# Four layers on one core: the last output unit of each stage computed in two token pieces, with the norm, the weight splits and the modulation groups reordered around it

### What does this kernel compute?

```python
def rms_norm(x, g):
    xf = x.astype(jnp.float32)
    y = xf * lax.rsqrt(jnp.mean(xf * xf, axis=-1, keepdims=True) + EPS)
    return (y * g.astype(jnp.float32)).astype(x.dtype)
...
        # first block, two layers (the context rows are left out here)
        h = rms_norm(x, g_mix[li]) * (1.0 + m_lat[1]) + m_lat[0]
        p = h @ w_in[li]
        ...
        x = x + m_lat[2] * (y @ w_out[li])
        h = rms_norm(x, g_ffn[li]) * (1.0 + m_lat[4]) + m_lat[3]
        x = x + m_lat[5] * conv_ffn(h, ffn_up[li], ffn_conv[li], ffn_conv_b[li], ffn_down[li])
...
        # second block, two layers
        h = h + mixed @ w_out[l]
        h = h + conv_glu_ffn(rms_norm_2(h, norm_ffn[l]), ffn_up[l], ffn_conv[l], ffn_down[l])
    return rms_norm_2(h, norm_final)
```

### What does the change do?

The last output unit of each stage (`jj == 7`) is computed in two token pieces, 256 and 256 (512 and 256 in layer 0), each with its own end signal. Residual, square, sum and root are done for each piece, and the norm that follows runs through all eight blocks of piece 0 and then of piece 1; the first pair of the next stage is computed piece by piece. The sums of piece 0 stand between the products of piece 1, those of piece 1 between the products of the first pair. On ScalarE the square of unit 7 now stands ahead of the weight splits of later views, or behind those of the next stage's first two views, which move to the end of the stage before. One view's low part moves from GpSimd to VectorE. `tensor_keep` is dropped at these places. In layer 0 one modulation group moves from before the first pair to between its two pieces. The last norm and the output go in two pieces too, with five output transfers in place of one.

```diff
         def segs_of(L):
-            return [(XL, 0, 512, 0), (XC, 512, 256, 1)] if L == 0 else [(XL, 0, 512, 0)]
+            return wide_of(0) if L == 0 else [(XL[:, :, 256 * i:256 * i + 256], 256 * i, 256, 0) for i in range(2)]
...
+        def tensor_sum_seven(e, w, tag, L, i, total, *ready):
+            _, c, n, _ = segs_of(L)[i]
+            w.wait_ge(sq_g.at(tag, "sum", 6), *ready)
+            e.matmul(bank(6 + i)[:, 0:n], C("ones"), total[:, c:c + n], start=True, stop=False)
+
+        def tensor_sum_last(e, w, tag, L, i, buf):
+            _, c, n, _ = segs_of(L)[i]
+            w.wait_ge(sq_a.at(tag, 7, i))
+            e.matmul(bank(6 + i)[:, 0:n], C("ones"), buf[:, c:c + n], start=False, stop=True).then_inc(*sum_mm.up(tag, 7, i))
...
+        def scalar_two_pieces(high, root, last_square):
+            root(0)
+            for k in range(8):
+                high(k, 0)
+                if k == 1:
+                    last_square()
+                if k == 4:
+                    root(1)
...
+        def tensor_fed_pieces(e, w, L, n, outs, operands, after, order=None):
+            _, wh, wl = weights_of(L, n)
+            order = order or list(range(VIEWS[L][n][2]))
+            w.wait_ge(whi_a.at(L, n), low_ready(L, n))
+            for i, out in enumerate(outs):
+                for at, k in enumerate(order):
+                    h, lo = operands(k, i)
+                    for x, (ww, t) in enumerate(((wh, h), (wh, lo), (wl, h))):
+                        mm = e.matmul(out, ww[:, k, :], t, start=at == 0 and x == 0, stop=at == len(order) - 1 and x == 2)
+                    if k == order[-1]:
+                        mm.then_inc(*(fed.up(L, n) if i else fed.up(L, n, "first")))
+                    after(i, at)
+
+        def tensor_fed_two_pieces(e, w, L, n, outs, operands, high_ready, low_ready_, before, after):
+            ws = [weights_of(L, n + j)[1:] for j in range(2)]
+            K = VIEWS[L][n][2]
+            for i in range(2):
+                before(i)
+                for k in range(K):
+                    h, lo, c = operands(k, i)
+                    m = h.shape[1]
+                    w.wait_ge(*high_ready(k, i))
+                    for j in range(2):
+                        w.wait_ge(whi_a.at(L, n + j))
+                        e.matmul(outs[j][:, c:c + m], ws[j][0][:, k, :], h, start=k == 0, stop=False)
+                    w.wait_ge(*low_ready_(k, i))
+                    for j in range(2):
+                        e.matmul(outs[j][:, c:c + m], ws[j][0][:, k, :], lo, start=False, stop=False)
+                        w.wait_ge(low_ready(L, n + j))
+                        mm = e.matmul(outs[j][:, c:c + m], ws[j][1][:, k, :], h, start=False, stop=k == K - 1)
+                        if i and k == K - 1:
+                            mm.then_inc(*fed.up(L, n + j))
+                    after(i, k)
+
+        def tensor_end(e, w, L, tag, total, last, *ready):
+            def after(i, at):
+                if (i, at) == (1, 0):
+                    for x in range(2):
+                        tensor_sum_seven(e, w, tag, L, x, total, *ready)
+                if (i, at) == (1, 2):
+                    tensor_sum_last(e, w, tag, L, 0, last)
+            return after
...
         def low_by_vector(L, n):
             if L < 2:
-                return n < 3 or n % 3 == 0
-            return n < 13 or n >= F_GATE + 8 and n % 3 == 0 or F_OUT - 8 <= n < F_OUT + 2
+                return n < 3 or n % 3 == 0 or n == 10
+            return n == F_UP + 2 or n < 13 or n >= F_GATE + 8 and n % 3 == 0 or F_OUT - 8 <= n < F_OUT + 2
...
         def vector_ffn_norm(e, w, L):
-            for k in range(9):
-                if k < 8:
-                    plain(k)
-                if k:
-                    low(k - 1)
+            for i in range(2):
+                for k in range(9):
+                    if k < 8:
+                        plain(k, i)
+                    if k:
+                        low(k - 1, i)
+                    if (i, k) == (0, 1):
+                        vector_out_residual(e, w, L, 7, 1)
+            vector_feed(e, w, L, first_up(L) + 2)
...
         def scalar_ffn_norm(e, w, L):
-            scalar_inverse_root(e, w, (L, "ffn"), segs_of(L), lambda i: f_root(L, i))
+            scalar_two_pieces(high, lambda i: scalar_root(e, w, (L, "ffn"), i, f_root(L, i)),
+                              lambda: scalar_last_square(e, w, (L, "ffn"), L, 1, last_square_out(L), res_v.at(L, "out", 7, 1)))
+            scalar_feed(e, w, L, first_up(L) + 2)
             for k in range(8):
+                high(k, 1)
...
         def tensor_ffn(e, w, L, beside):
                     if x == 0:
-                        next(beside, None)
-                        for j in range(2) if L == 0 else (0,):
-                            free("up", 0, j)
-                        tensor_keep(e, w, 2 * (TURN[L]["up", 0, 0] % 3), 5 if L else 2)
-                        tensor_fed_two(e, w, L, n, [ffn_psum(L, "up", 0, j) for j in range(2)], pieces, lambda k: f_high(L, k),
-                                       lambda k: f_low(L, k))
+                        def before(i):
+                            if i:
+                                next(beside, None)
+                            w.wait_ge(res_v.at(L, "out", 6, len(wide_of(L)) - 1))
+                            if L == 0:
+                                w.wait_ge(res_v.at(0, "out", 7, i))
+
+                        def after(i, k):
+                            if (i, k) == (0, 2):
+                                tensor_sum_last(e, w, (L, "ffn"), L, 1, last_square_out(L))
...
         def scalar_ffn(e, w, L, beside):
+                            for v in range(2) if L < 3 else ():
+                                if L == 0:
+                                    scalar_proj_feed(e, w, 1, v)
+                                else:
+                                    scalar_feed(e, w, L + 1, v)
+                            scalar_last_square(e, w, tag, L, 0, last_square_f(L), last_square_free(L), res_v.at(L, "ffn", 7, 0))
...
+        def vector_norm_out(e, w, tag):
+            for i in range(2):
+                c = 256 * i
+                for k in range(8):
+                    w.wait_ge(norm_a.at("inv", tag, i), (in_vec, 16))
+                    e.scalar_tensor_tensor(out=HL[:, k, c:c + 256], in0=XL[:, k, c:c + 256], scalar=vc("norm_final_2", k), in1=final_root(i),
+                                           op0=MUL, op1=MUL).then_inc(*u_v.up(tag, k, i))
+                    if (i, k) == (0, 1):
+                        vector_ffn_residual(e, w, 3, 7, 1)
...
         def sync_program(e):
-            w.wait_ge(u_v.at((4, "out"), 7, 0))
-            e.dma_start(d["out"], HL[:, :, :]).then_inc(out_sem, 16)
-            w.wait_ge((out_sem, 16))
+            parts = [(0, 0, 4), (0, 4, 8), (1, 0, 4), (1, 4, 6), (1, 6, 8)]
+            for i, a, b in parts:
+                c = 256 * i
+                w.wait_ge(u_v.at((4, "out"), b - 1, i))
+                e.dma_start(d["out"][:, a:b, c:c + 256], HL[:, a:b, c:c + 256]).then_inc(out_sem, 16)
+            w.wait_ge((out_sem, 16 * len(parts)))
```

### Where does the old version spend its time?

How to read it: one execution, slowest core, us unless ns; L and a number is a source line. 1 busy time by engine, 2 the same in 40 slices (tenths; PEclk the granted TensorE clock), 3 DMA queues, 4 the chain that set the end, 5 groups by cost and what they waited for, 6 DMA issues and landing times.

```text
span 3921.5 us, 60347 instructions
## 1 busy us (share of the span) xinstructions
PE 3790.9 (97%) x25728; PEld 3018.0 (77%) x25728; DVE 1768.3 (45%) x2717; ACT 1469.4 (37%) x2362; POOL 1164.8 (30%) x665
## 2 busy tenths in 40 slices
PE   8989999999999999999999999999999999999998
PEld 6866778888887678887667788788876777887886
DVE  3366433333355643435856423444368463234333
ACT  3246332322334643332453233433335433334333
POOL 0010222222301033342332236433423322363333
PEclk9999999999999999999999999999999999999999
DMA  5113133321213122222111022222221101222222
GB/s 220 65 51 130 65 125 107 113 78 64 71 57 121 44 92 96 100 75 86 60 39 40 34 86 104 93 92 97 86 81 54 47 32 39 97 102 86 97 95 78
DMA packets 60202, 323.50 MB, mean 82 GB/s; under 512 B 6048, under 2 KB 6176, under 8 KB 34080
## 3 DMA queue, kind: packets, MB, share of 16 engines
q1 hardware_dynamic: 59936, 319.65, 23.1%
HBM read 317.53 MB, written 2.10 MB: 82 GB/s over the span
## 4 chain that ended last, share of the span: by engine, by line
PE 87%; DVE 7%; ACT 3%; issue 1%; DMA 1%; SPq 0%; POOL 0%; DVEq 0%; ACTq 0%; POOLq 0%
PE ps L1606 54%; PE ps L1617 4%; PE ps L762 4%; PE ps L793 3%; PE ps L2670 3%; PE ps L1105 2%; PE ps L2299 2%; PE ps L3172 1%; PE ps L1140 1%; PE ps L2745 1%; PE ps L2767 1%; PE ps L1120 1%; PE ps L2765 1%; PE ps L2287 1%; PE ps L1152 1%
## 5 line engine op out<-in xcount | busy, mean ns | idle before, releaser
L1578 POOL TENSOR_TENSOR PWL<-ring,PWH 128x1024 fp32r<-128x1024 f32 (+2 forms) x114 | 261.0, 2289 | 641.8 <-ACT PWH L1564 641.8
L1992 DVE SCALAR_TENSOR_TENSOR ftmp<-ps,vec,ftmp 128x511 f32<-128x511 f32 (+2 forms) x440 | 301.7, 695 | 326.5 <-ACT ftmp L1946 208.6
L1578 POOL TENSOR_TENSOR WL<-ring,WH 128x1024 fp32r<-128x1024 f32 (+3 forms) x102 | 227.3, 2229 | 602.3 <-ACT WH L1564 602.3
L1564 ACT ACTIVATE PWH<-ring 128x1024 fp32r<-128x1024 f32 (+2 forms) x216 | 211.9, 983 | 448.8 <-PE ps L1606 405.5
L1564 ACT ACTIVATE WH<-ring 128x1024 fp32r<-128x1024 f32 (+3 forms) x160 | 158.8, 993 | 535.4 <-PE ps L1606 505.4
L1606 PE MATMUL ps<-FH,WH 128*128 128x512 f32 x1008 | 306.4, 358 | 0.0
L1606 PE MATMUL ps<-FL,WH 128*128 128x512 f32 x1008 | 304.5, 356 | 0.0
L1606 PE MATMUL ps<-FH,WL 128*128 128x512 f32 x1008 | 304.4, 356 | 0.0
L1578 POOL TENSOR_TENSOR PW3L<-ring,PW3H 128x1024 fp32r<-128x1024 f32 (+2 forms) x90 | 204.6, 2274 | 274.5 <-ACT PW3H L1564 274.3
L1571 DVE TENSOR_TENSOR PWL<-ring,PWH 128x1024 fp32r<-128x1024 f32 (+2 forms) x102 | 125.4, 1231 | 344.5 <-ACT PWH L1564 344.3
L2015 POOL TENSOR_TENSOR ftmp<-ftmp 128x512 f32<-128x512 f32 (+1 forms) x88 | 126.0, 1432 | 227.9 <-DVE ftmp L1992 227.5
(11 more groups left out here) (625 smaller groups left out, 9764.6 us busy)
## 6 DMA issues: line engine op xcount, KB each, us to landing
ring<-in_wup SPq DMA_DIRECT2D x88, 1024.0 KB, 4.8
ring<-in_wgate SPq DMA_DIRECT2D x24, 1024.0 KB, 4.8
ring<-in_wada SPq DMA_DIRECT2D x22, 1024.0 KB, 4.8
ring<-in_wdown SPq DMA_DIRECT2D x24, 896.0 KB, 4.6
adab<-in_wada SPq DMA_DIRECT2D x40, 512.0 KB, 5.8
ring<-in_win SPq DMA_DIRECT2D x18, 1024.0 KB, 4.8
ring<-in_wout SPq DMA_DIRECT2D x16, 1024.0 KB, 4.8
ring<-in_wdown SPq DMA_DIRECT2D x12, 1024.0 KB, 4.9
```

The lines of the kernel that those rows point to most:

```text
L1564: e.activation(wh, view, ACT.Copy).then_inc(*whi_a.up(L, n))
L1578: e.tensor_tensor(wl, view, wh.bitcast(F32), SUB).then_inc(*wlo_g.up(L, n))
L1992: e.scalar_tensor_tensor(out=dst, in0=src, scalar=conv_cols(L, ch, a), in1=dst, op0=MUL, op1=ADD).then_inc(*(ffn_v.up(L, "tap", x, j, c) i ...
```

### How long did it take before?

| | before |
|---|---|
| median of 3 runs | 3927.28 us |
| profiled execution, its own time | 3923.47 us |
| its span | 3921.5 us |
| TensorE (PE) busy | 3790.9 us, 97% |
| VectorE (DVE) busy | 1768.3 us, 45% |
| ScalarE (ACT) busy | 1469.4 us, 37% |
| GpSimd (POOL) busy | 1164.8 us, 30% |
| mean granted TensorE clock | 0.994 |
| chain that ended last: PE, DVE, ACT | 87%, 7%, 3% of the span |

### What was predicted before the run?

The prediction took TensorE to bound the kernel, idle at seams between stages. Gains of 16.5 us (512-token seams), 9 (768-token seams) and 6.5 (tail) sum to 32 us, giving 3895 us, range 3884 to 3910.

### Did it help?

About level: a run takes 0.24% less time than it did.

After the change the median is 3915.39 us in 8 runs (3910.17 to 3925.68), against 3928.69 us in 8 runs of the kernel before. The ratio is 0.9976 with a 95% interval of 0.9965 to 0.9986: faster, by 0.24%, where 0.8% was forecast. The two medians lie 13.3 us apart, 0.34%; the ratio stands for 9.4 us. By the ratio the change is within 0.3%, an outcome to which the prediction gave a chance of 0.07. The profiled execution has a span of 3911.5 us, 10.0 less than before; its mean granted TensorE clock is 0.992. The profiled execution of the kernel before, 3923.47 us, was one of its faster ones, so the two traces differ by less than the medians.

The account below looks back on a forecast made before the run.

Parts of the forecast that it names:

- the closed gap: At a 512-token seam, TensorE ends at about 3.7 us, the first new operand comes at 3.5; the 5.72 us gap nearly closes.
- the new pace: In the first pair after a 512-token seam, VectorE needs 33 half steps, 13.2 us, where the pair took 11.5 before.
- the end of the pair: At a 512-token seam, counted from the first half's end, the pair ends near 16.8 us instead of 20.1.
- five seams of 512 tokens: Stage ends where a sum of squares must finish before the next product: 3.3 us gain each, 16.5 in all.
- the first operand: At a 512-token seam, the first new operand is ready 3.5 us after the end of the first half.
- the row's length: VectorE's norm work at a 512-token seam: 33 half-wide steps, 13.2 us, with a vector step at 0.40 us.
- The seams with 768 tokens: Two seams in the first layer, which keep a wide first half: 4.5 us gain each, 9 in all.
- The tail: After the last product: scaling starts earlier and most of the output leaves before the last step, 6.5 us gain.
- The strongest way to the other side: Half-wide vector steps of 0.6 us outlast the closed gap by 3 us at seven seams; near 3945 us; slower 0.03.

### Why was the prediction right or wrong?

- **The direction, the closed gap and the new pace: right.** The forecast was that running the norm on half of the tokens while TensorE computes the other half closes the gap of 5.7 us at a stage's end, and that VectorE's half-wide steps then pace the first pair of the next stage. At layer 2's mixer end (layers are counted from 0) TensorE now waits 0.27 us for the first product of the pair. The kernel got faster, 3928.69 to 3915.39 us by the medians.
- **The main cause of the small gain is VectorE.** Its row of norm steps (scaling 0.40, subtraction 0.34 or 0.40 us, sixteen of each and one residual) lasts 13.6 us at layer 2's mixer end, waits included, and paces the first pair, for which TensorE needed 11.5 us before and takes 14.0 now. With the subtractions cut to 8 columns in three layers the three pairs got 5.4 us shorter, and the kernel took 3906.41 us, 19.2 less than the kernel before measured beside it. In layer 1, two pieces of 256 cost VectorE 0.80 us where one of 512 cost 0.66, while TensorE's products cost the same in halves: an engine that had slack became the bound.
- **The size: wrong, and the step that failed is the end of the pair.** The prediction took 3.3 us for each of five seams of 512 tokens; they gave 0.55 to 1.6, 6.3 instead of 16.5. Counted from the end of the last unit's first half, it let the pair end at 16.8 us, where VectorE's row ends (3.5 for the first operand and 13.2 for 33 steps), and so gave almost nothing to what stands behind the row. At layer 2's mixer end the row ran from 3.3 to 17.0 us, close to the forecast, but the third view of weights, the one behind the pair, started at 18.3: 1.4 us pass behind the row (2484.36 to 2485.73), most of the 1.7 us by which this seam missed. In that time VectorE subtracts for the third view's low part, 1.23 us, and TensorE finishes the products of the last blocks. With that weight split cut to 8 columns on both engines the pair got only 0.4 us shorter, as 0.9 us of products still followed the row: the split itself, which the prediction named, is not the main cost.
- **More was lost at the other seams of 512 tokens.** In layer 1 each subtraction takes 0.40 us, as it adds the modulation, and sixteen times 0.06 is the other 1.0 us that this layer's mixer end lacks against layer 2's. At the feed-forward ends of layers 1 and 2 a copy of the pair's result stands behind the third view's subtraction on VectorE, and two products behind the copy: 3.0 us pass from the row's end to the third view at layer 1's (1787.19 to 1790.20).
- **That the row's length came out near is in part luck.** It was priced as 33 steps of 0.40, 13.2 us. Measured are 12.2 us of steps, because the subtractions take 0.34, and 1.4 of waits for ScalarE, which the forecast left out. The first operand was put at 3.5 us and its product came at 4.35 (2467.41 to 2471.76): in the chain the sums (0.86 and 0.45 us) and six products of the second half (0.71) stand on TensorE ahead of the root. This did not add to the loss at the pair's end, as VectorE's row begins with the first scaling, at 3.3 us.
- **The seams with 768 tokens: 3.1 us instead of 9, a term that was given without a count of VectorE's row.** Layer 0's feed-forward end gave 0.6, not 4.5. There the norm kept its 512-wide steps, and the third view waits for VectorE's whole row: from its first scaling to the third view 15.0 us passed before (1075.16 to 1090.14) and 16.7 after (1068.54 to 1085.21). The change also drops the products that kept TensorE busy ahead of this pair, and the granted clock fell to 0.60 over the pair's first 4 us; with them put back 0.7 us came back, measured in the trace. At layer 0's mixer end, which gave 2.5, the modulation group that stood in the gap now takes 1.0 us of TensorE between the two pieces; no run tested what it costs.
- **The tail: right in kind, 4.8 instead of 6.5 us.** In the chain the first root stands behind the sum of units 0 to 6 and three blocks of the second piece; no run moved them.
- **Not foreseen: 5 us given back in the second block's mixers, perhaps in part by chance.** In five traces of kernels with the change, whose other edits leave these mixers alone, they took 1287.9 to 1292.4 us, in the one trace of before 1286.0. The granted clock tells part of it, below; another part is a wait of 2.9 us in the recurrent mixer of layer 2, which the profile gives no releaser for and which was 2.9, 2.0 and 1.7 us in three of the four other traces and missing in one. Whether the change causes any of it stays open.
- **The strongest way to the other side did not happen.** It needed half-wide steps of 0.6 us; they took 0.34 to 0.40, near the 0.40 that the profile before had shown.

### What carries over to other kernels?

When a serial chain at a seam is cut into halves to run beside the big engine, add up every engine's work for the halves, not only the length of the chain: what bounds the new stretch is the engine whose steps and waits add up to most, here VectorE at 0.40 us for 256 columns and 0.66 for 512. Add what still stands behind its last step, here 1.4 us. Count the gap that is to be won against the busy time of the bounding engine in the whole stretch, from the last stage's unit to the first unit that waits for nothing new; a gap of 5.7 us was worth 1.6. Before small work goes to GpSimd to relieve VectorE, look at whether the two would run at the same time.

### What did the runs show of the hardware?

A VectorE step costs more than its share when it is halved: 0.66 us for a scaling at 512 columns in the kernel before and 0.40 at 256 after, from one step's start to the next, so about 0.14 us of a step does not depend on its width (2 x 0.40 - 0.66). The steps at 512 columns, in the chain of before:

```profile
1077.45 0.66 DVE ar L526
1078.12 0.66 DVE PXL L532
```

The Trainium skill ("VectorE: DVE Perf Modes", the section on the TRN2 errata) says that SBUF-source operations pay a fixed extra per instruction and that many small tiles pay it each time; the rows agree in kind.

TensorE's products show no such cost: 144 of 256 columns in 16.86 us, 0.117 each, and 24 of 512 in 5.55, 0.23 each.

The granted clock fell at some waits and not at others of like length. In layer 2's attention the change (the first two stretches are layers 2 and 3) shows

```profile
1896.00:1900.00 4.00, 3.31 (x8) 2.65 (x9) 3.86 (x10) 0.55 (x2) 1.80 (x1) 0.61 0.30 60
2961.00:2966.00 5.00, 4.04 (x11) 3.26 (x12) 4.79 (x11) 0.81 (x3) 2.06 (x1) 0.66 0.29 97
```

where the kernel before has, at the same place of layer 2,

```profile
1903.00:1907.00 4.00, 3.75 (x18) 2.83 (x19) 3.86 (x9) 0.10 (x1) 1.37 (x1) 1.00 0.35 116
```

TensorE had waited 2.55 us ahead of the first of these and 2.83 us ahead of the last, on the same rounding of ScalarE. In the chain twelve products at this place take 4.58 us instead of 3.0, about 1.6 us each time; the chain before has two such groups in the two attentions, the chain after four. What makes the difference between these waits was not tried.
